# The mLSTM mixer with keys on partitions, its heads placed between weight products, and its norm applied behind the output product

## What was changed

- The gate columns are projected second, with the 8 gates on partitions and the 256 tokens along the row (24 matmuls of 256 columns). The turns of q and k, the softplus, the running sums and a running maximum over the tokens (eight doubling steps on DVE on 4 partitions) are placed behind later pieces of the projection.
- Scores are made with keys on partitions, so that the weights need no turn; values come out with features on partitions. No row maxima or row sums are taken on DVE: the sums of the weights and of the squares are matmuls with a column of ones.
- Scores and values of the heads stand on PE between the four pieces of o's projection. o is turned by PE before its sigmoid.
- The division and the norm of a head are applied as one scale of a token behind the output product: each output piece is taken in two parts of one head each, and DVE scales and adds 16 results of 128x512 into Y, where the kernel before copied 4.
- The sublayer that follows waits for the last adds.

The diff, cut to its core (removed lines stand in the listing above):

```diff
+        def project_tensor(pe, t, lhs, widths, depth=2, arrived=None, behind=None, narrow=None):
             for j, n in enumerate(widths):
                 pe.wait_ge(proj_act, t.proj.at(1 if j == 0 else 0))
@@ -506,7 +531,13 @@
                 for k in range(depth):
                     split_arrived(pe, t)
                     wh, wl = parts(t, n)
-                    for tt in range(NT):
+                    if j == narrow:
+                        for b in range(KH):
+                            last = product(ps[0:n, 2 * (j % 2), 0:S], (wh[:, b, :], wl[:, b, :]),
+                                           (XTh[:, k * KH + b, :], XTl[:, k * KH + b, :]),
+                                           start=(k == 0 and b == 0), stop=(k == depth - 1 and b == KH - 1))
+                    for tt in range(0 if j == narrow else NT):
                         if j == 0 and arrived:
...
                 if s == 1 and l == 0:
-                    root_pool(pool, 8)
+                    mlstm_pool(pool)
                 elif s == 1:
...
+        ML_X = [512, 8] + [512] * 3
+        ML_G = 1
+        mlp_proj = flat[:, 0:NT * 2 * (ML_QK + ML_V)].rearrange("p (t n) -> p t n", t=NT)
+        ML_AT = {0: 0, 2: ML_QK, 3: 2 * ML_QK, 4: 2 * ML_QK + 512, 5: 2 * ML_QK + ML_V, 6: 2 * ML_QK + ML_V + 512}
+        ml_v = lambda h, st, b: mlp_proj[:, st, 2 * ML_QK + h * ML_DV + b * P:2 * ML_QK + h * ML_DV + (b + 1) * P]
...
+        OUT_BANKS = [2, 6, 0, 2, 6, 0, 2, 6]
...
+            w, wo = A["ml_w_in_2"][0], A["ml_w_out_2"][0]
+            for c0, n in ((0, 512), (2 * (ML_QK + ML_V), 8), (ML_QK, 512), (2 * ML_QK, 512), (2 * ML_QK + 512, 512),
+                          (2 * ML_QK + ML_V, 512), (2 * ML_QK + ML_V + 512, 512)):
+                project_sync(sp, t, w, c0, [n])
+            for k in range(2):
+                for j in range(2):
+                    load_piece(sp, t, blocks_of(wo[k * KH * P:(k + 1) * KH * P, j * 512:(j + 1) * 512]))
         def mlstm_tensor(pe, t):
...
+            def turn(src, bank):
+                for b in range(4):
+                    for tt in range(NT):
+                        last = nc.tensor.transpose(ps[:, bank + b // 2, (b % 2) * S + tt * P:(b % 2) * S + (tt + 1) * P],
+                                                   src(b, tt), ident[:, :])
+                return last
+            def columns(j):
+                return lambda b, tt: mlp_proj[:, tt, ML_AT[j] + b * P:ML_AT[j] + (b + 1) * P]
+            def moved(more=1):
+                pe.wait_ge(proj_act, t.proj.at(more))
+                pe.wait_ge(proj_dve, t.proj.at(more))
+            def gate_columns():
+                pe.wait_ge(gates_moved, 1)
+                for tt in range(NT):
+                    last = nc.tensor.matmul(ps[:, 7, 8 * tt:8 * tt + 8], gateT[:, tt * P:(tt + 1) * P], ident[0:8, 0:8],
                                             start=True, stop=True)
                 last.then_inc(pe_did, 1)
+            def gate_sums():
                 pe.wait_ge(dve_did, t.dve_step.at(2))
...
+                for tt in range(NT):
+                    for st in range(NT):
+                        last = nc.tensor.matmul(ps[:, 7, 4 * tt:4 * tt + 4], cum[:, st, tt * P:(tt + 1) * P],
+                                                small[:, 6, 4 * st:4 * st + 4], start=(st == 0), stop=(st == NT - 1))
                 last.then_inc(pe_did, 1)
...
+            def a_rows():
+                pe.wait_ge(dve_did, t.dve_step.at(3))
+                for tt in range(NT):
+                    last = nc.tensor.transpose(ps[0:4, 7, tt * P:(tt + 1) * P], a_tok[:, 4 * tt:4 * tt + 4], ident[:, :])
+                last.then_inc(pe_did, 1)
+            def maximum_rows():
+                pe.wait_ge(dve_did, t.dve_step.at(4))
+                for h in range(ML_HEADS):
+                    last = nc.tensor.matmul(ps[:, 6 + h // 2, (h % 2) * S:(h % 2 + 1) * S],
+                                            ident[0:4, h:h + 1].to_broadcast([4, P]), rowT[0:4, 0, :],
+                                            start=True, stop=True)
+                    if h % 2:
+                        last.then_inc(ml_rows, 1)
+            def scores(h):
+                pe.wait_ge(ml_turned_out, 4)
+                if h >= 2:
+                    pe.wait_ge(ml_scored, h - 1)
+                nc.tensor.matmul(ps[:, 4 + h % 2, 0:S], kT[:, h, 0:P], qT[:, h, :], start=True, stop=True)
+                nc.tensor.matmul(ps[:, 4 + h % 2, S:384], kT[:, h, P:S], qT[:, h, P:S], start=True,
+                                 stop=True).then_inc(ml_score_done, 1)
+            def values(h):
+                pe.wait_ge(ml_weighed, h + 1)
+                if h < 2:
+                    pe.wait_ge(ml_bound, 2 * (h + 1))
+                else:
+                    pe.wait_ge(ml_moved, h - 1)
+                for b in range(2):
+                    out_ = ps[:, 6 + h % 2, b * S:(b + 1) * S]
+                    nc.tensor.matmul(out_, ml_v(h, 0, b), ml_weight(h)[:, 0:S], start=True, stop=False)
+                    last = nc.tensor.matmul(out_[:, P:S], ml_v(h, 1, b), ml_weight(h)[:, S:384], start=False, stop=True)
+                last.then_inc(ml_valued, 1)
+            def token_sums():
+                pe.wait_ge(ml_scored, 4)
+                for tt in range(NT):
+                    nc.tensor.matmul(ps[:, 4, 4 * tt:4 * tt + 4], rowT[0:4, 0, tt * P:(tt + 1) * P], ident[0:4, 0:4],
+                                     start=True, stop=True)
+                for h in range(ML_HEADS):
+                    w = ml_weight(h)
+                    nc.tensor.matmul(ps[:, 4, 8 + h:9 + h], w[:, 0:P], ones[:, 0:1], start=True, stop=True)
+                    nc.tensor.matmul(ps[:, 4, 12 + h:13 + h], w[:, P:S], ones[:, 0:1], start=True, stop=False)
+                    nc.tensor.matmul(ps[:, 4, 12 + h:13 + h], w[:, S:384], ones[:, 0:1], start=False, stop=True)
+                for h in range(ML_HEADS):
+                    square_sums(h)
+            def square_sums(h):
+                pe.wait_ge(ml_squared, h + 1)
+                for tt in range(NT):
+                    for b in range(2):
+                        c = 16 + 4 * tt + h
+                        last = nc.tensor.matmul(ps[:, 5, c:c + 1],
+                                                ml_sq[:, h % 2, b * S + tt * P:b * S + (tt + 1) * P], ones[:, 0:1],
+                                                start=(b == 0), stop=(b == 1))
+                last.then_inc(ml_summed, 1)
+            def o_unit(i):
+                j, k = 5 + i // 2, i % 2
+                if k == 0:
+                    moved(0)
+                split_arrived(pe, t)
+                wh, wl = parts(t, 512)
+                for tt in range(NT):
+                    for b in range(KH):
+                        last = product(ps[:, 2 * (j % 2) + tt, :], x_lhs(k * KH + b, tt), (wh[:, b, :], wl[:, b, :]),
+                                       start=(k == 0 and b == 0), stop=(k == 1 and b == KH - 1))
+                last.then_inc(piece_done, 1)
+                t.add(raw=1, piece=1)
+                if k:
+                    t.add(proj=1)
+            def out_part(i, hh):
+                k, v = (i - 4) // 2, 2 * (i - 4) + hh
+                if hh == 0:
+                    split_arrived(pe, t)
+                wh, wl = parts(t, 512)
+                pe.wait_ge(ml_low, 4 * k + 2 * hh + 2)
+                if v >= 3:
+                    pe.wait_ge(ml_added, 2 * (v - 2))
+                for tt in range(NT):
+                    for b in (2 * hh, 2 * hh + 1):
+                        last = product(ps[:, OUT_BANKS[v] + tt, :], o_lhs(KH * k + b, tt), (wh[:, b, :], wl[:, b, :]),
+                                       start=(b == 2 * hh), stop=(b == 2 * hh + 1))
+                    if tt == 0:
+                        last.then_inc(ml_half, 1)
+                if hh == 0:
+                    last.then_inc(ml_whole, 1)
+                else:
+                    last.then_inc(piece_done, 1)
+                    t.add(raw=1, piece=1)
+            def o_turn(part):
+                if part:
+                    pe.wait_ge(o_turned_out, 2)
+                for i in range(2):
+                    for tt in range(NT):
+                        last = nc.tensor.transpose(ps[:, 5, i * S + tt * P:i * S + (tt + 1) * P],
+                                                   columns(6)(2 * part + i, tt), ident[:, :])
+                last.then_inc(o_turned, 1)
+            def behind(j):
+                if j == ML_G:
+                    moved(0)
+                    turn(columns(0), 4).then_inc(ml_turned, 1)
+                    gate_columns()
+                elif j == 2:
+                    gate_sums()
+                elif j == 3:
+                    moved(0)
+                    pe.wait_ge(ml_turned_out, 2)
+                    turn(columns(2), 4).then_inc(ml_turned, 1)
+                    a_rows()
+                elif j == 4:
+                    maximum_rows()
```

(253 more changed lines are left out.)

172 lines of the change are left out of this document (53 added, 119 removed).

## The program it belongs to

```python
def _mlstm_chunk(carry, xs):
    C, n, m = carry
    q, k, v, ig, lf = xs
    L = q.shape[2]
    causal = jnp.tril(jnp.ones((L, L), dtype=bool))
    b = jnp.cumsum(lf, axis=-1)
    log_d = jnp.where(causal, b[..., :, None] - b[..., None, :] + ig[..., None, :], -jnp.inf)
    m_inter = b + m[..., None]
    m_t = jnp.maximum(jnp.max(log_d, axis=-1), m_inter)
    s = jnp.einsum('bhtd,bhsd->bhts', q, k) * jnp.exp(log_d - m_t[..., None])
    inter = jnp.exp(m_inter - m_t)
    num = jnp.einsum('bhts,bhsv->bhtv', s, v) + inter[..., None] * jnp.einsum('bhtd,bhdv->bhtv', q, C)
    den = jnp.sum(s, axis=-1) + inter * jnp.einsum('bhtd,bhd->bht', q, n)
    h = num / jnp.maximum(jnp.abs(den), jnp.exp(-m_t))[..., None]
    ...

def mlstm_mixer(h, w_in, b_gate, norm_w, w_out):
    B, S, _ = h.shape
    proj = h @ w_in
    q, k, v, o, gates = jnp.split(proj, [ML_QK, 2 * ML_QK, 2 * ML_QK + ML_V, 2 * ML_QK + 2 * ML_V], axis=-1)
    ...
    k = k.reshape(B, S, ML_HEADS, ML_DK).astype(f32) * (ML_DK ** -0.5)
    gates = gates.astype(f32) + b_gate.astype(f32)
    ig, fg = jnp.split(gates, 2, axis=-1)
    lf = jax.nn.log_sigmoid(fg)
    ...
    hs = hs * lax.rsqrt(jnp.mean(hs * hs, axis=-1, keepdims=True) + EPS)
    hs = hs.reshape(B, S, ML_V) * norm_w.astype(f32) * jax.nn.sigmoid(o.astype(f32))
    return hs.astype(h.dtype) @ w_out
```

## Where the time went without the edit

| what | value |
|---|---|
| median of 3 runs | 2654.12 us (2648.6 to 2655.5) |
| the profiled execution's own time | 2653.08 us |
| its span | 2651.3 us |
| PE busy, share of the span | 2256.7 us, 85% |
| DVE busy | 1151.6 us, 43% |
| ACT busy | 817.6 us, 31% |
| POOL busy | 222.6 us, 8% |
| mean granted TensorE clock | 0.9 |

### Profiler output for the unedited kernel

One profiled execution on the slowest core, in us unless ns is written; L12 is line 12 of the kernel. 1 busy time (PEld: TensorE's weight loads), 2 busy tenths in 40 slices (PEclk: granted clock), 3 DMA queues, 4 the chain that ended last, 5 costly groups with the idle time before them and its releaser, 6 DMA issues.

```text
span 2651.3 us, 29254 instructions
## 1 busy us (share of the span) xinstructions
PE 2256.7 (85%) x10914; PEld 1543.4 (58%) x10914; DVE 1151.6 (43%) x1539; ACT 817.6 (31%) x1061; POOL 222.6 (8%) x259
## 2 busy tenths in 40 slices
PE   5969769998687976899949989559989998898998
PEld 4835443443573534343337867247877886676787
DVE  2454450000544435000055564355565556767455
ACT  2324320001242422000023333133443334485333
POOL 4000011111000001222110010010010001001000
PEclk9978779999797877999979989569999998998999
DMA  9565529998456643999955544025546544423553
GB/s 172 165 238 201 185 95 398 416 410 340 134 168 231 205 163 127 406 414 399 364 191 176 188 155 156 32 71 175 190 143 191 182 159 159 135 97 118 176 179 122
DMA packets 213823, 545.12 MB, mean 206 GB/s; under 512 B 25085, under 2 KB 52829, under 8 KB 188225
## 3 DMA queue, kind: packets, MB, share of 16 engines
q1 hardware_dynamic: 187456, 507.74, 53.3%
q0 software_dynamic: 18320, 22.55, 3.6%
q10 hardware_dynamic: 7920, 13.18, 1.4%
HBM read 611.92 MB, written 13.25 MB: 236 GB/s over the span
## 4 chain that ended last, share of the span: by engine, by line
issue 43%; PE 39%; DVE 6%; DMA 5%; DVEq 2%; POOL 2%; ACT 2%; POOLq 1%; ACTq 0%; SPq 0%
PE ps L1218 8%; PE ps L479 4%; PE ps L1241 4%; PE ps L480 4%; PE ps L481 4%; PE ps L1254 3%; PE ps L933 2%; DMA ring<-in_ada_w 2%; PE ps L1276 2%; DMA ring<-in_w_in 1%; PE ps L1203 1%; POOL rs L2172 1%; DMA proj<-in_w 1%; POOLq L2171 1%; PE ps L1735 1%
## 5 line engine op out<-in xcount | busy, mean ns | idle before, releaser
L457 DVE TENSOR_TENSOR w_lo<-ring,w_hi 128x2048 fp32r<-128x2048 f32 (+3 forms) x232 | 502.6, 2168 | 534.6 <-ACT w_hi L450 531.0
L450 ACT CAST w_hi<-ring 128x2048 fp32r<-128x2048 f32 (+3 forms) x232 | 419.0, 1808 | 699.0 <-PE ps L481 662.7
L479 PE MATMUL ps<-w_hi,XTh 128*128 128x512 f32 (+3 forms) x1344 | 522.4, 389 | 19.8 <-DVE w_lo L457 7.7
L480 PE MATMUL ps<-w_lo,XTh 128*128 128x512 f32 (+3 forms) x1344 | 516.7, 384 | 0.0
L481 PE MATMUL ps<-w_hi,XTl 128*128 128x512 f32 (+3 forms) x1344 | 516.1, 384 | 0.0
L479 PEld LDWEIGHTS ps<-w_hi,XTh 128*128 128x128 f32 x1344 | 260.0, 193 | 75.6 <-issue 15.1
L481 PEld LDWEIGHTS ps<-w_hi,XTl 128*128 128x128 f32 x1344 | 259.6, 193 | 50.1
L480 PEld LDWEIGHTS ps<-w_lo,XTh 128*128 128x128 f32 x1344 | 260.4, 194 | 47.1
L933 PE MATMUL ps<-ring,mid 128*32 128x512 f32 x576 | 107.1, 769 | 60.3 <-DMA ring<-in_ada_w 37.4
L479 PE MATMUL ps<-w_hi,hTh 128*128 128x512 f32 x320 | 125.0, 391 | 0.0
L480 PE MATMUL ps<-w_lo,hTh 128*128 128x512 f32 x320 | 124.6, 389 | 0.0
(11 more groups left out here) (472 smaller groups left out, 2986.3 us busy)
## 6 DMA issues: line engine op xcount, KB each, us to landing
moe_w<-in_w SPq DMA_DIRECT2D x144, 1024.0 KB
ring<-in_ffn_w SPq DMA_DIRECT2D x128, 1024.0 KB, 5.1
ring<-in_ada_w SPq DMA_DIRECT2D x72, 1024.0 KB, 6.4
proj<-in_w SPq DMA_DIRECT2D x48, 1024.0 KB
ring<-in_w_in SPq DMA_DIRECT2D x32, 948.0 KB, 5.1
ring<-in_mb_w_in SPq DMA_DIRECT2D x20, 1024.0 KB, 5.1
ring<-in_ml_w_in SPq DMA_DIRECT2D x12, 1024.0 KB, 5.3
ring<-in_w_out SPq DMA_DIRECT2D x8, 1024.0 KB, 6.2
```

Of the source, the lines that this page charges most:

```text
L450: nc.scalar.copy(w_hi[:, i, 0:n], ring[:, j, 0:n]).then_inc(hi_ready, 1)
L457: nc.vector.tensor_tensor(w_lo[:, i, 0:n], ring[:, j, 0:n], w_hi[:, i, 0:n].bitcast(F32), ALU.subtract).then_inc(raw_used, 1)
L479: nc.tensor.matmul(out, sh, mh, start=start, stop=False)
L480: nc.tensor.matmul(out, sh, ml, start=False, stop=False)
```

## A guess before measuring

The serial stretch of hops between PE, DVE and ACT was taken as the bound. PE work of 117 to 121 us, 8 to 12 us of waits and 1 us of adds gave about 130 us, 62 us less: 2592 us, range 2578 to 2610.

## Timing with the edit

Change in run time: -2.4%.

The kernel after takes 2589.32 us, the median of 4 runs (2586.65 to 2593.88), beside 2652.89 us before. The ratio is 0.9764 with a 95% interval of 0.9744 to 0.9784.

A forecast was written before the change was run, and what follows sets the result against it.

The forecast's parts named there:

- the last adds: End of the mixer: 1 us allowed for DVE's last adds, beside the waits.
- The small work on PE: Turns, scores, values, rows and column sums on PE in the mixer: 22 to 25 us in all at full clock.
- The 16 weight pieces with a slow start: Mixer on PE: 384 matmuls, 88 to 90 us, and nearly 3 us more for a first piece beginning at half clock.
- The waits: PE not quite full in the mixer: 8 to 12 us, most likely ahead of the first output part and behind the maxima.
- room for 16 adds: DVE gets 16 adds of about 0.7 us but loses maxima, sums and three passes of 2.3 us.
- the account of the 90 us: Gates, heads, norm and turns: PE does 10 to 12 us of work in 20; the rest can hide behind pieces.
- no weights move in the 90 us: Stretch from gates to turns before the change, some 90 us: claimed to have no weight traffic.
- The rival: Placed steps become waits between pieces at half clock, 90 us stay, 16 serial adds: about 2662 us; chance of slower 0.02.

## Looking back

### Why the prediction was right in its total, and which step failed

**The main cause.** In the kernel before, PE's weight products stood still for 90 us while gates, four heads one after the other, norm and turns passed between PE, DVE and ACT. The kernel after takes 130.8 us for the mixer instead of 192.7 us, and 2589.3 us in all instead of 2652.9 us. Two thirds of this came without any step placed between weight pieces: with the new form and every step behind the projection, the kernel took 2610.7 us, 40.8 us less than the kernel before beside it (2651.5 us). The other 21.4 us come from the placing.

**What the form's 41 us are made of.** With the same serial form held to one head at a time the kernel took 2632.0 us, 19.7 us less than the kernel before beside it (2651.7 us). These 19.7 us are the shorter steps, and the 21.3 us between 2632.0 and 2610.7 us are the heads overlapping. By stages, the shorter steps made the four heads 15.4 us shorter (52.4 to 37.0 us, a single one 13.4 to 8.9 us) and the sums, norm and turn behind them 11.1 us shorter (21.0 to 9.9 us), while the gates ahead of them took 5.8 us more (17.3 to 23.1 us). Overlapped, the heads took 14.3 us, with the square sums then behind them. The overlap is a matter of order and of room: the scores of two heads stand ahead of their values, and scores and values each go to two banks in turn. It does not follow from making the running maximum once, since the kernel with one head at a time made it once too. Whether the old form's heads could overlap was not tried, so it is open whether these 21.3 us need the new form. The old form with the heads' norm left out took 7.8 us less than before.

**What the placing's 21 us are made of.** With the gates placed and the heads behind all of o, the kernel took 2594.3 us: 16.5 us are the gates' chain hidden behind projection pieces, and some 5 us, close to the spread of the runs, the heads. In the old form, placing o's four pieces in the heads gave 20.2 us. Its heads then took 51.7 us with the pieces in them and 52.4 us without. So the same placing is worth 20 us where the heads are long and 5 us where they are short, and the shares above hold for the order in which they were taken.

**The forecast of 2592 us** took PE's work as 117 to 121 us, allowed 8 to 12 us of waits and 1 us for the last adds, and came to about 130 us. The mixer took 130.8 us, so this sum was right to 1 us. Its terms:
- The small work on PE (turns, scores, values, sums) was estimated at 22 to 25 us. The trace after has about 25 us of it, 2.6 us of them because the column sums fell to half clock. This step holds, though it was worked out from 40 us of the 90.7 us stretch, which held 22.4 of its 39.4 us of PE's busy time.
- The 16 weight pieces with a slow start were put at 91 to 93 us. They took about 96 us: 89.6 us at full clock, and 6.3 us because products ran at half clock at three places, the start (2.5 us more), after the column sums (2.2 us) and after the wait that ends at 1680.2 us (1.6 us). This term was too small.
- The waits were put at 8 to 12 us. PE's idle stretches are 1.84 us for the gate columns, 3.75 us for the copy of o and 0.32 us, 5.9 us in all. This term was too large, and the two errors cancel. That the sum came out within 1 us is luck to this extent.
- The waits were expected ahead of the first output part and behind the maxima. The large one came behind the first half of the first output part, and none came behind the maxima, whose eight steps end at 1626.1 us on DVE while PE has a piece until 1628.5 us.
- DVE was said to have room for 16 adds. It has: its busy time in the mixer is 69.1 us of 130.8 us, and the last add ends 1.2 us after PE's last product begins.

**The step that failed** is the account of the 90 us. The prediction said that what is off PE "can hide behind the pieces", as if nearly all of it still had to be hidden. Between the projection and the output product lie 90.7 us in the kernel before, with PE idle for 51.3 us. With the new form and nothing placed the same stretch takes 50.3 us, with PE idle for 18.0 us: 33 of the 51 us of waiting were gone before anything was hidden. The sum came out right because it was a sum of PE's work in the kernel after, and that doesn't ask where the rest went. The prediction also said that no weights move in the 90 us. They do in the first 17.3 us of it (121 GB/s); this changed nothing in the sum.

**The rival**, that placed steps become waits between pieces and the kernel ends at 2662 us, is refuted: 25 us in the middle of the mixer have PE full at clock 1.00. The Trainium skill, "Perfetto Trace Analysis", section "Optimization Strategy", says that a kernel with regimes of different limits may gain from interleaving them besides improving each. Here the interleaving gave 21 us and the work on the chain itself 41 us.

### What to carry to other kernels

When steps of other engines leave PE waiting, count first what the chain itself could lose: letting the heads overlap was worth as much as all the placing (21.3 and 21.4 us), and the shorter steps inside a head nearly as much (19.7 us). If a stage can be filled up, forecast it by the filling engine's work plus waits, and make a serial version of the new form if you want to know which part earned what. Here the longest dependent chain was the one worth placing: the gates' chain of tiny steps gave 16.5 us, the heads some 5 us.

### What the runs showed of the hardware

The clock fell while PE was never idle. PE's timeline after, around the sums with a column of ones as the moving operand and a full weight load each:

```profile
1658.76 0.36 PE L2443 MATMUL ps<-ones,heads 128*128 128x1 f32 x2
...
1659.42 1.89 PE L2454 MATMUL ps<-ones,temp 128*128 128x1 f32 x11
...
1665.65 0.77 PE L504 MATMUL ps<-w_hi,XTh 128*128 128x512 f32 x1
1666.23 0.63 PE L505 MATMUL ps<-w_lo,XTh 128*128 128x512 f32 x1
1666.65 0.63 PE L506 MATMUL ps<-w_hi,XTl 128*128 128x512 f32 x1
```

And finer windows of the kernel after:

```profile
1655.00:1659.00 4.00, 4.00 (x35) 3.73 (x33) 0.00 (x0) 0.00 (x0) 0.00 (x0) 1.00 0.23 89
1659.00:1663.00 4.00, 4.00 (x26) 4.00 (x25) 0.00 (x0) 1.60 (x4) 0.00 (x0) 0.64 0.00 0
1663.00:1667.00 4.00, 4.00 (x17) 3.79 (x17) 1.62 (x1) 3.97 (x5) 0.00 (x0) 0.50 0.00 0
1667.00:1671.00 4.00, 4.00 (x12) 3.12 (x11) 3.68 (x10) 2.46 (x6) 0.00 (x0) 0.58 0.42 159
1671.00:1675.00 4.00, 4.00 (x19) 3.24 (x18) 0.00 (x0) 1.30 (x1) 0.00 (x0) 1.00 0.27 103
```

The busy share is full throughout, the sums begin at clock 1.00 (2.4 GHz) and end at 0.50 (1.2 GHz). The 512-column products behind them are 0.43 us apart, against 0.23 us later. Before the clock fell PE had done one-column matmuls and nothing else since 1656.7 us, and the profile calls it busy throughout. With the new form and no step placed, the clock fell in the same sums, from 1.00 between 1684 and 1687 us to 0.58 in the next 3 us, with PE busy for 3.00 us of 3 in both. The price here is some 2.6 us in the sums themselves (32 records in 6.2 us, at 0.11 us each they would be 3.6 us) and 2.2 us in the piece behind them. The Trainium skill, "TensorE: Matmul & The Clock Gate", section "What's actually happening", says that the clock is set by how busy PE has been recently, with 1.2 GHz as the idle state. By that rule the clock should stay high here, as the profile's busy time stays full; the trace agrees on the two levels, but shows the fall at a busy time of 4.00 us in 4. What makes it fall is not shown by these runs, and whether spreading the sums between wider products avoids it wasn't tried.
